# Gate blocks that read weights and tokens in other orders within a hybrid decoder step

## The chip, the cores and the metric

The kernel runs on 1 core of one Trainium2 chip. The metric is the device time of one execution in microseconds (us); lower is better. [...]

## The reference, cut to what matters

One decoder layer for 256 prompt tokens and 8 sample tokens, 264 tokens in all, with a model width of 2048. What bears on this case is the combined projection and its gates:

```python
xn = rmsnorm(x, g_mix)
z = xn @ w_in                                   # 2816 columns of u, v, p, q, then 3 * 2048 gate columns
gates = sigmoid(gate_pre).reshape(bsz, L, 3, D_MODEL)
merged = gates[:, :, 0] * (br_a @ w_br_a) + gates[:, :, 1] * (br_b @ w_br_b) + gates[:, :, 2] * (br_c @ w_br_c)
x = x + merged @ w_o
```

A mixture of 32 experts follows (top 1 of 4 groups, then top 2 of its 8 experts), and a final RMSNorm.

## The kernel before, in words

Dense weights come from memory as *units*: 2048 rows by 128 output columns, 1 MB each, packed on the host so that a partition holds 16 rows of 128 values (`pack_units`, function `put`: row index `j` outside, column `c` inside). The DMA queue of SyncE loads a unit into one of two buffers (`raw`), after VectorE is done with the buffer's previous unit. ScalarE rounds it into `w_hi` (fp32r, line 855), and VectorE writes the rest, `w_lo = raw - w_hi` (line 1152), each in two pieces of eight rows. There are two pairs of `w_hi` and `w_lo`, so TensorE can work on one unit while the next is split.

TensorE takes a unit in `three_products` (lines 1655 to 1666): for each of the 16 row blocks `j` three matmuls into one PSUM bank, `w_hi` with `xn_hi`, `w_hi` with `xn_lo`, and `w_lo` with `xn_hi`. The weight block, 128 by 128, is the stationary operand, and the 264 tokens of row block `j` are streamed past it. A unit is 48 matmuls; each has a weight load of its own, also where two in a row use the same block. In memory, the 128 values of a weight block lie side by side in each partition, and so do the 264 tokens and the 264 results.

The order of work on TensorE is written out by hand. Memory keys and values come first (`first_keys`, `memory`, `values`; the first two stream 256 columns, the last streams 512 weight columns past stationary tokens). Then come 22 units of the projection (`blk`), mixed with attention and pooling. Then there are eight groups of eight units: six gate units, `gates(g, u)` with `u` from 0 to 5, and two branch units, `branches(g)`, that go through the same `three_products`. The unit's parity `u % 2` chooses the buffer and the PSUM bank; ScalarE empties that bank through a sigmoid. The out-projection (16 units) and the router come next, and then eight expert rounds, each of 24 chunks of 2 MB of expert weights.

The first chunks of expert weights are put into the queue during the last of the eight groups (line 609), the next ones in the out-projection, and all others when a buffer of earlier chunks is free.

Of the kernel before, what the change touches and what calls it, by code (L numbers as in the profile page):

```python
# [12 lines left out]
P = 128  # L13
D = 2048
KT = D // P
# [15 lines left out]
SCALE = float(DH) ** -0.5  # L31
CAP = 32
TINY = 2.0 ** -126
EPR = 4
ROUNDS = NX // EPR
CHUNK = 4096
# [7 lines left out]
N_MKV, N_Z, N_GRP = 8, 22, 8  # L44
# [5 lines left out]
GATE_COL = 2816  # L50
# [73 lines left out]
def branch_kernel(nc, io, outs):  # L124
# [5 lines left out]
    with ctx:  # L130
# [3 lines left out]
        def sem(name):  # L134
            return ctx.enter_context(nc.semaphore(name))

        start = -(-nc.sbuf_base // 32) * 32
# [10 lines left out]
        bank = [ctx.enter_context(nc.psum_tensor(f"bank{i}", [P, 512], F32)) for i in range(8)]  # L148

        def view(t, at, *dims):  # L150
            n = 1
            for d in dims:
                n *= d
            v = t[:, at:at + n]
            if len(dims) == 1:
                return v
            names = "abc"[:len(dims)]
            pat = f"p ({' '.join(names)}) -> p {' '.join(names)}"
            return v.rearrange(pat, **dict(zip(names, dims)))
# [68 lines left out]
        def split_part(name, at, n):  # L228
            return nc.alloc_sbuf_tensor_at(name, [P, n], F32R, offset=arena + 4 * at)
# [4 lines left out]
        w_hi = [split_part(f"w_hi{b}", UNIT0 + b * CHUNK, KT * P).rearrange("p (j c) -> p j c", j=KT) for b in range(2)]  # L234
        w_lo = [split_part(f"w_lo{b}", UNIT0 + b * CHUNK + KT * P, KT * P).rearrange("p (j c) -> p j c", j=KT)
                for b in range(2)]
# [7 lines left out]
        xn_hi, br_hi, br_lo, xn_lo = [v.rearrange("p (j t) -> p j t", j=KT) for v in three]  # L244
# [70 lines left out]
        at = 4096  # L315
        combx = view(side, at, 3, NX + EPR)
        comb = combx[:, :, 0:NX].rearrange("p t (g e) -> p t g e", g=NG)
        at += 108
        pos = view(side, at, 3, NX + EPR)
        at += 108  # L320
# [6 lines left out]
        lgb = view(side, at + 576, 36)  # L327
        Pw = side[:, at:at + 384].rearrange("p (t e c) -> p t e c", t=3, e=EPR)
        Pwf = view(side, at, 3, P)
# [8 lines left out]
        xgT = view(side, 0, KT, P)  # L338
        P01 = trunk[:, CHUNK + 3 * D + KT * P:].rearrange("p (t e c) -> p t e c", t=3, e=EPR)
        P01f = view(trunk, CHUNK + 3 * D + KT * P, 3, P)  # L340
# [41 lines left out]
        z_ready, z_done = sem("z_ready"), sem("z_done")  # L382
# [42 lines left out]
        def lo_after(n, g=0):  # L425

            return lo_done, g * (8 * PIECES) + PIECES * (N_MKV + n + 1)
# [307 lines left out]
        def _(pool):  # L735
# [38 lines left out]
            nc.gpsimd.memset(ones, 1.0).then_inc(pool_chain, 1)  # L774
            nc.gpsimd.memset(tie, TINY).then_inc(pool_chain, 1)
            pool.wait_ge(pool_chain, 3)
# [56 lines left out]
            pool.wait_ge(p_step, 3)  # L833
            G.tensor_tensor(Pw, P01, combx[:, :, 0:EPR].unsqueeze(3).to_broadcast([P, 3, EPR, CAP]), ALU.mult).then_inc(p_ready, 1)
            G.tensor_copy(combx[:, :, NX:NX + EPR], combx[:, :, 0:EPR]).then_inc(comb_ok, 1)
# [802 lines left out]
        def _(pe):  # L1638
            mm, tr = nc.tensor.matmul, nc.tensor.transpose

            def aux(job):

                if job >= AUX:
                    pe.wait_ge(aux_done, job - AUX + 1)
                return bank[2 + (job + TURN) % AUX]
# [6 lines left out]

            pe.wait_ge(id_ok, 1)

            def three_products(ps, b, x_hi, x_lo, k0, k1, lo, rows=None):

                for j in range(k0, k1):
                    if j % (KT // PIECES) == 0:
                        pe.wait_ge(lo[0], lo[1] + (j * PIECES // KT + 1 - PIECES))
                    if rows:  # L1660
                        rows(j)
                    n = x_hi.shape[2]
                    mm(ps[:, 0:n], w_hi[b][:, j, :], x_hi[:, j, :], start=j == k0, stop=False)  # L1663
                    mm(ps[:, 0:n], w_hi[b][:, j, :], x_lo[:, j, :], start=False, stop=False)  # L1664
                    ins = mm(ps[:, 0:n], w_lo[b][:, j, :], x_hi[:, j, :], start=False, stop=j == k1 - 1)  # L1665
                return ins

            def in_parts(signal, count):
# [6 lines left out]
            def blk(n):  # L1675

                three_products(z(Z_V + n), n % 2, xn_hi, xn_lo, 0, KT, lo_after(n),
                               in_parts(xn_ready, 4) if n == 0 else None).then_inc(z_ready, 1)

            def memory(n):  # L1680

                three_products(z(n), n % 2, mem_hi, mem_lo, 0, KT, lo_after(n - N_MKV),
                               None).then_inc(z_ready, 1)
# [100 lines left out]
            for t, (t0, cnt) in enumerate(TILES):  # L1784
                for i in range(2):
                    ps, n = aux(A_VN + 2 * t + i), 4 - 2 * i
                    for g in range(n):
                        ins = tr(ps[0:cnt, g * P:(g + 1) * P], vT[:, 4 * i + g, t0:t0 + cnt], ident[:, :])
# [16 lines left out]
            ps = aux(A_ST)  # L1805
            pe.wait_ge(aux_done, A_SS + 1)
            for m in range(2):
                ins = tr(ps[:, m * P:(m + 1) * P], Ps[:, m * P:(m + 1) * P], ident[:, :])
# [15 lines left out]
            ps = aux(A_OT)  # L1824
# [6 lines left out]
            for t in range(2):  # L1831
                for i in range(2):
                    ps, n = aux(A_MX + 2 * t + i), 4 - 2 * i
                    for g in range(n):
                        ins = mm(ps[:, g * P:(g + 1) * P], vN[:, t, (4 * i + g) * P:(4 * i + g + 1) * P], wsT[:, 4 * i + g, :],
                                 start=True, stop=True)
                    ins.then_inc(aux_ready, 1)
            ps = aux(A_MX + 4)
            for g in range(GG):
                ins = tr(ps[:, g * TS:(g + 1) * TS], vN[0:TS, 2, g * P:(g + 1) * P], ident[0:TS, 0:TS])  # L1840
# [20 lines left out]

            def gates(g, u):
                pe.wait_ge(z_done, g * 6 + (Z_G + u - 1))
                three_products(bank[u % 2], u % 2, xn_hi, xn_lo, 0, KT, lo_after(N_Z + u, g)).then_inc(z_ready, 1)

            def branches(g):
                pe.wait_ge(br_split, 3)
                for b in range(2):
# [4 lines left out]
                    ins.then_inc(br_ready, 1)  # L1873

            gates(0, 0)
            pooled()
            for u in range(1, 6):
                gates(0, u)
            branches(0)
            with pe.Fori(1, N_GRP) as g:  # L1880
                for u in range(6):
                    gates(g, u)
                branches(g)
# [25 lines left out]
            for u in range(JOINT):  # L1909
                b, lo = u % 2, lo_after(N_OUT + K_JOINT + u)  # L1910
                for i in range(JOINT):
# [6 lines left out]
                    for jj in range(QUARTER):  # L1918
                        j, at = QUARTER * u + jj, QUARTER * i + jj
# [4 lines left out]
                        ins = mm(joint[:, 0:T], w_lo[b][:, at, :], mg_hi[:, j, :], start=False, stop=j == KT - 1)  # L1924
# [31 lines left out]
            for t in range(3):  # L1956
                ins = mm(bank[7][:, t * LG:(t + 1) * LG], lgT[0:64 + LG, t * P:(t + 1) * P], fold[0:64 + LG, :], start=True, stop=True)
# [5 lines left out]
            ps = bank[6]  # L1963
            mm(ps[:, 0:3 * NX], tri, sel4[:, 0:3 * NX], start=True, stop=False)
            for u in range(2):
                ins = mm(ps[:, (u + 1) * NX:3 * NX].rearrange("p (t x) -> p t x", x=NX), ones,
                         self_[:, u, :].unsqueeze(1).to_broadcast([P, 2 - u, NX]), start=False, stop=u == 1)
# [3 lines left out]
            for u in range(3):  # L1971
                ins = mm(bank[3][:, 0:NX], ones, self_[:, u, :], start=u == 0, stop=u == 2)
# [27 lines left out]
            for jj, (b, signal) in enumerate(((7, first_turned), (2, aux_ready))):  # L2000
                for t in range(3):
                    pe.wait_ge(p_step, t + 1)
                    n = (P, P, KS)[t]
                    ins = mm(bank[b][:, 0:P], xr[0:n, t, jj, :], P01f[0:n, t, :], start=t == 0, stop=t == 2)
# [192 lines left out]
def pack_units(w_mkv, w_in, w_br_a, w_br_b, w_br_c, w_o):  # L2197

    import numpy as np

    out = np.empty((N_UNIT, P, KT, P), np.float32)

    def put(m, cols):
        out[m] = cols.reshape(KT, P, P).transpose(1, 0, 2)

    mkv, win, wo = np.asarray(w_mkv)[0], np.asarray(w_in)[0], np.asarray(w_o)[0]
    branches = np.concatenate([np.asarray(w)[0] for w in (w_br_a, w_br_b, w_br_c)])
    for m in range(NH):
        put(m, mkv[:, m * P:(m + 1) * P])
        rows = mkv[4 * m * P:4 * (m + 1) * P, 512:1024]  # L2210
        out[NH + m] = rows.reshape(4, P, 512).transpose(1, 0, 2).reshape(P, KT, P)
    for n in range(N_Z):
        c0 = Z_COLS[n // 2] + n % 2 * P
        put(N_MKV + n, win[:, c0:c0 + P])
    for g in range(N_GRP):
        for u in range(8):
            c0 = g * CC + u % 2 * P
            put(N_MKV + N_Z + 8 * g + u, branches[:, c0:c0 + P] if u >= 6 else
                win[:, GATE_COL + u // 2 * D + c0:GATE_COL + u // 2 * D + c0 + P])
    for k in range(K_JOINT):  # L2220
        put(N_MKV + N_OUT + k, wo[:, k * P:(k + 1) * P])
    last = wo[:, K_JOINT * P:].reshape(JOINT, QUARTER, P, JOINT, P)
    out[N_MKV + N_OUT + K_JOINT:] = last.transpose(0, 2, 3, 1, 4).reshape(JOINT, P, KT, P)
    return out.reshape(N_UNIT, P, KT * P)
# [88 lines left out]
```

## Time and profile before

| | us |
|---|---|
| time, median of 2 runs | 1585.02 |
| lowest and highest run | 1584.88, 1585.15 |
| the profiled execution's own time | 1583.71 |
| its span, first to last instruction | 1582.0 |
| TensorE busy with matmuls | 1344.8 |
| VectorE busy | 556.0 |
| ScalarE busy | 407.3 |

Busy time of TensorE is modelled: its matmuls overlap each other, so the distance between the starts of two matmuls tells the pace, and not the time shown for one. "PE" is the matmul side of TensorE and "PEld" its weight loads, which run beside the matmuls. SyncE, ScalarE and GpSimd are SP, ACT and POOL, and VectorE is DVE.

### The profile page before, as it was taken

Reading aid. Unit: us, or ns where it says so; the run is one execution under the profiler, and the core shown is the slowest. Engines: PE = TensorE matmul, PEld = TensorE weight load, DVE = VectorE, ACT = ScalarE, POOL = GpSimd, SP = SyncE. Lnnn points to the kernel's source line nnn. Section 1 sums busy time; section 2 is a strip of 40 time slices with the busy share of each in tenths; the row PEclk is TensorE's granted clock in tenths of the full one; section 3 lists DMA queues with packets and bytes.
Section 4 is the critical chain, followed back from the end, with each engine's and each line's share of the span. In section 5 each row is a group of like instructions: output and inputs, shape, how many; then the busy total and the mean of one; then the engine's idle time right before and its main releaser. Section 6 shows DMA issues by size and latency. Waiting matters only on the chain.

```text
span 1582.0 us, 24041 instructions
## 1 busy us (share of the span) xinstructions
PE 1344.8 (85%) x9971; PEld 918.4 (58%) x9971; DVE 556.0 (35%) x898; ACT 407.3 (26%) x623; POOL 20.4 (1%) x54
## 2 busy tenths in 40 slices
PE   9999999999999999999778578488488397497497
PEld 8999999999999999963222232232132132132231
DVE  6657765554555555432112112012012021021024
ACT  7545343333333344322102002002002002002003
POOL 0000000000000000010000000000000000000000
PEclk9999999999999999999989889789789799699699
DMA  9767445545455669799999999999999999999997
GB/s 371 294 264 280 159 160 187 186 160 191 180 186 186 260 234 390 279 393 428 437 434 435 437 427 437 437 427 440 434 427 442 432 427 443 432 425 442 428 428 313
DMA packets 40696, 544.68 MB, mean 344 GB/s; under 512 B 5560, under 2 KB 7736, under 8 KB 13504
## 3 DMA queue, kind: packets, MB, share of 16 engines
q1 hardware_dynamic: 40360, 543.96, 83.6%
q8 instruction: 35, 0.57, 0.1%
q14 instruction: 13, 0.11, 0.0%
q10 hardware_dynamic: 288, 0.04, 0.0%
HBM read 540.30 MB, written 3.68 MB: 344 GB/s over the span
## 4 chain that ended last, share of the span: by engine, by line
PE 62%; DMA 36%; ACT 1%; DVE 1%; issue 0%; SPq 0%; ACTq 0%; DVEq 0%
DMA ring<-in_expert_chunks 36%; PE bank L1663 12%; PE bank L1664 12%; PE bank L1665 12%; PE bank L2132 6%; PE bank L2135 5%; PE bank L1990 3%; PE bank L2049 1%; PE bank L1982 1%; PE bank L2041 1%; PE bank L2125 1%; PE bank L2037 1%; PE bank L1922 1%; PE bank L1924 0%; PE bank L1923 0%
## 5 line engine op out<-in xcount | busy, mean ns | idle before, releaser
L1152 DVE TENSOR_TENSOR w_lo<-ring,w_hi 128x1024 fp32r<-128x1024 f32 x216 | 255.8, 1225 | 224.9 <-ACT w_hi L855 224.3
L1663 PE MATMUL bank<-xn_hi,w_hi 128*128 128x264 f32 x1120 | 318.9, 285 | 0.0
L1664 PE MATMUL bank<-xn_lo,w_hi 128*128 128x264 f32 x1120 | 317.4, 283 | 0.0
L1665 PE MATMUL bank<-xn_hi,w_lo 128*128 128x264 f32 x1120 | 317.1, 283 | 0.0
L855 ACT ACTIVATE w_hi<-ring 128x1024 fp32r<-128x1024 f32 x216 | 217.1, 1052 | 373.5 <-PE bank L1665 319.1
L1663 PEld LDWEIGHTS bank<-xn_hi,w_hi 128*128 128x128 f32 x1120 | 210.9, 188 | 1.5 <-issue 1.4
L1664 PEld LDWEIGHTS bank<-xn_lo,w_hi 128*128 128x128 f32 x1120 | 211.1, 188 | 0.1
L1665 PEld LDWEIGHTS bank<-xn_hi,w_lo 128*128 128x128 f32 x1120 | 210.0, 187 | 0.0
L2132 PE MATMUL bank<-side 128*32 128x512 f32 x1024 | 130.0, 644 | 93.5 <-DMA side<-in_expert_chunks 93.3
L2132 PE MATMUL bank<-ring,side 128*32 128x512 f32 x752 | 102.4, 667 | 92.9 <-DMA ring<-in_expert_chunks 92.9
L1563 DVE TENSOR_SCALAR side<-bank,small 128x128 f32<-128x128 f32 x56 | 19.6, 351 | 373.4 <-PE bank L1990 373.4
L2132 PEld LDWEIGHTS bank<-side 128*32 128x32 f32 x1024 | 30.8, 115 | 163.7 <-DMA side<-in_expert_chunks 97.1
L1990 PEld LDWEIGHTS bank<-trunk,x_all 128*128 128x128 f32 (+1 forms) x672 | 84.2, 201 | 55.9 <-issue 55.9
L1097 ACT ACTIVATE side<-bank 128x512 f32<-128x512 f32 x32 | 19.1, 597 | 331.4 <-PE bank L2135 302.6
L2132 PEld LDWEIGHTS bank<-ring,side 128*32 128x32 f32 x752 | 20.9, 116 | 141.7 <-DMA ring<-in_expert_chunks 94.3
L1092 ACT ACTIVATE side<-bank,small 128x512 f32<-128x512 f32 x8 | 5.5, 687 | 378.1 <-PE bank L2132 378.1
L2135 PE MATMUL bank<-ring,side 128*32 128x512 f32 x704 | 91.2, 642 | 12.9 <-DMA ring<-in_expert_chunks 11.4
L1990 PE MATMUL bank<-trunk,x_all 128*128 128x128 f32 (+1 forms) x672 | 94.7, 293 | 0.0
L2049 PE MATMUL bank<-side 128*128 128x512 f32 x144 | 72.2, 623 | 18.7 <-ACT side L1097 18.7
L1556 DVE TENSOR_TENSOR trunk<-trunk,bank 128x512 f32<-128x512 f32 x48 | 33.0, 687 | 133.2 <-PE bank L2049 133.2
L1663 PE MATMUL bank<-br_hi,w_hi 128*128 128x264 f32 x256 | 72.6, 284 | 0.0
L1664 PE MATMUL bank<-br_lo,w_hi 128*128 128x264 f32 x256 | 72.5, 283 | 0.0
(333 smaller groups left out, 1586.1 us busy)
## 6 DMA issues: line engine op xcount, KB each, us to landing
ring<-in_dense_units SPq DMA_DIRECT2D x108, 1024.0 KB, 4.8
ring<-in_expert_chunks SPq DMA_DIRECT2D x27, 4096.0 KB, 22.0
trunk<-in_expert_chunks SPq DMA_DIRECT2D x13, 4096.0 KB, 35.0
ring<-in_expert_chunks SPq DMA_DIRECT2D x14, 2048.0 KB, 11.9
side<-in_expert_chunks SPq DMA_DIRECT2D x4, 4096.0 KB, 30.2
side<-in_expert_chunks SPq DMA_DIRECT2D x5, 2048.0 KB, 10.9
trunk<-in_expert_chunks SPq DMA_DIRECT2D x5, 2048.0 KB, 16.6
ring<-in_expert_chunks SPq DMA_DIRECT2D x5, 1024.0 KB, 8.4
```

Source lines behind the costliest of these rows:

```text
L855: nc.scalar.activation(w_hi[b][:, js, :], raw[b][:, js, :], ACT.Copy).then_inc(hi_done, 1)
L1097: nc.scalar.activation(y[:, n % 2, :], bank[2 + n][:, :], ACT.Copy).then_inc(y_ready, 1)
L1152: V.tensor_tensor(w_lo[n % 2][:, js, :], raw[n % 2][:, js, :], w_hi[n % 2][:, js, :], ALU.subtract).then_inc(lo_done, 1)
L1556: V.tensor_tensor(xv, xv, like(t, bank[7 - (job + t) % 2][p0:p1, :]), ALU.add).then_inc(aux_done, 1)
L1563: V.tensor_scalar(xgT[:, 2 * q, :], bank[7][:, 0:P], gffnr[:, 2 * q:2 * q + 1], None, ALU.mult).then_inc(even_taken, 1)
L1663: mm(ps[:, 0:n], w_hi[b][:, j, :], x_hi[:, j, :], start=j == k0, stop=False)
L1664: mm(ps[:, 0:n], w_hi[b][:, j, :], x_lo[:, j, :], start=False, stop=False)
L1665: ins = mm(ps[:, 0:n], w_lo[b][:, j, :], x_hi[:, j, :], start=False, stop=j == k1 - 1)
L1990: ins = mm(bank[b][:, 0:P], xr[0:n, t, j, :], P01f[0:n, t, :], start=t == 0, stop=t == 2)
L2049: mm(ps[0:cnt, :], PwT[:, t0:t0 + cnt], y[:, n % 2, :], start=True, stop=True).then_inc(aux_ready, 1)
L2132: ins = mm(bank[c // 8][sl, :], xgT[:, j, sl], weights(c, jj, e, first), start=j == 0, stop=j == KT - 1)
L2135: ins = mm(bank[2 + n][sl, :], hT[:, j, sl], weights(c, jj, e, first), start=j == 0, stop=j == 3)
```

## The change

Gate units read their operands in other orders, set by two new tables that are indexed by the unit's place `u` in its group. The computed values stay the same.

- `GATE_STRIDE`: the stationary weights of a gate unit are packed so that 1, 2, 4 or 8 row blocks are interleaved: with `n` blocks, the 128 values of one block lie `n` values apart in each partition (4 bytes times `n`). Units 0 and 1 of a group stay as they were, units 2 and 3 have a step of 8 bytes, unit 4 of 16 bytes, unit 5 of 32 bytes. The host packs them so; the DMA, ScalarE's and VectorE's splitting go over whole pieces in memory order, as before.
- `GATE_BACK`: units 1 and 3 stream their 264 tokens from the last to the first, and write the 264 results in PSUM from the last to the first.

Branch units, the projection's other units and the out-projection are called without `u`, so they keep step 1 and the forward order.

```diff
+GATE_STRIDE = (1, 1, 2, 2, 4, 8)
+GATE_BACK = (False, True, False, True, False, False)
...
-            def three_products(ps, b, x_hi, x_lo, k0, k1, lo, rows=None):
+            def row(w, j, u):
+                n = GATE_STRIDE[u]
+                if n == 1:
+                    return w[:, j, :]
+                return w.rearrange("p j c -> p (j c)").rearrange("p (a c i) -> p a i c", c=P, i=n)[:, j // n, j % n, :]
+
+            def way(v, u):
+                return v[:, ::-1] if GATE_BACK[u] else v
+
+            def three_products(ps, b, x_hi, x_lo, k0, k1, lo, rows=None, u=0):
...
-                    mm(ps[:, 0:n], w_hi[b][:, j, :], x_hi[:, j, :], start=j == k0, stop=False)
-                    mm(ps[:, 0:n], w_hi[b][:, j, :], x_lo[:, j, :], start=False, stop=False)
-                    ins = mm(ps[:, 0:n], w_lo[b][:, j, :], x_hi[:, j, :], start=False, stop=j == k1 - 1)
+                    mm(way(ps[:, 0:n], u), row(w_hi[b], j, u), way(x_hi[:, j, :], u), start=j == k0, stop=False)
+                    mm(way(ps[:, 0:n], u), row(w_hi[b], j, u), way(x_lo[:, j, :], u), start=False, stop=False)
+                    ins = mm(way(ps[:, 0:n], u), row(w_lo[b], j, u), way(x_hi[:, j, :], u), start=False, stop=j == k1 - 1)
...
-                three_products(bank[u % 2], u % 2, xn_hi, xn_lo, 0, KT, lo_after(N_Z + u, g)).then_inc(z_ready, 1)
+                three_products(bank[u % 2], u % 2, xn_hi, xn_lo, 0, KT, lo_after(N_Z + u, g), None, u).then_inc(z_ready, 1)
...
-    def put(m, cols):
-        out[m] = cols.reshape(KT, P, P).transpose(1, 0, 2)
+    def put(m, cols, n=1):
+        out[m] = cols.reshape(KT // n, n, P, P).transpose(2, 0, 3, 1).reshape(P, KT, P)
...
-                win[:, GATE_COL + u // 2 * D + c0:GATE_COL + u // 2 * D + c0 + P])
+                win[:, GATE_COL + u // 2 * D + c0:GATE_COL + u // 2 * D + c0 + P], GATE_STRIDE[u] if u < 6 else 1)
```

## Rows read from the trace of the kernel before

**Rows 1.** The page: span, busy shares, 40 slices, and shares of the last chain.

```profile
span 1582.0 us, 24041 instructions
PE 1344.8 (85%) x9971; PEld 918.4 (58%) x9971; DVE 556.0 (35%) x898; ACT 407.3 (26%) x623; POOL 20.4 (1%) x54
...
PEclk9999999999999999999989889789789799699699
DMA  9767445545455669799999999999999999999997
...
PE 62%; DMA 36%; ACT 1%; DVE 1%; issue 0%; SPq 0%; ACTq 0%; DVEq 0%
```

**Rows 2.** Windows of one group each: engines' busy us (instructions), clock, DMA share, GB/s.

```profile
core 0: us, PE busy (x) PEld busy (x) DVE busy (x) ACT busy (x) POOL busy (x), PEclk, DMA share, GB/s
296.96:343.36 46.40, 46.40 (x386) 46.40 (x385) 24.10 (x30) 17.72 (x22) 0.00 (x0) 1.00 0.51 180
482.56:528.96 46.40, 46.40 (x387) 46.40 (x385) 24.10 (x30) 17.72 (x22) 0.00 (x0) 1.00 0.49 181
```

**Rows 3.** Waits from 245 to 580 us: us in total, times, longest us.

```profile
ACT w_hi L855 <- PE bank L1665: 199.8, 56, 3.8
DVE w_lo L1152 <- ACT w_hi L855: 157.0, 51, 5.3
ACT w_hi L855 <- DMA ring<-in_dense_units: 8.0, 2, 6.4
```

**Rows 4.** Timeline of PE, 264 columns, a group's start: start us, us, what.

```profile
296.96 0.28 PE L1663 MATMUL bank<-br_hi,w_hi 128*128 128x264 f32 x1
297.08 0.28 PE L1664 MATMUL bank<-br_lo,w_hi 128*128 128x264 f32 x1
...
343.36 0.28 PE L1663 MATMUL bank<-br_hi,w_hi 128*128 128x264 f32 x1
```

**Rows 5.** Timeline of PE, 256 columns, memory keys: first and last of 74.

```profile
19.21 0.28 PE L1664 MATMUL bank<-mem_lo,w_hi 128*128 128x256 f32 x1
...
27.96 0.28 PE L1665 MATMUL bank<-mem_hi,w_lo 128*128 128x256 f32 x1
```

**Rows 6.** Timeline of PE, 512 columns, memory values: first and last of 69.

```profile
36.14 0.39 PE L1700 MATMUL bank<-w_lo,mem_hi 128*128 128x512 f32 x1
...
51.56 0.39 PE L1699 MATMUL bank<-w_hi,mem_lo 128*128 128x512 f32 x1
```

**Rows 7.** Weight loads by line and shape: busy us, mean ns | idle before.

```profile
L1664 PEld LDWEIGHTS bank<-xn_lo,w_hi 128*128 128x128 f32 x1120 | 211.1, 188 | 0.1
L1946 PEld LDWEIGHTS bank<-small,side 128*128 128x128 f32 x12 | 1.5, 191 | 0.4 <-DVE side L1467 0.4
L2028 PEld LDWEIGHTS bank<-side 128*104 128x104 f32 x14 | 2.4, 170 | 3.5 <-issue 3.5
L1752 PEld LDWEIGHTS bank<-x_all,side 128*32 128x32 f32 x128 | 3.4, 110 | 0.5 <-DVE trunk L1278 0.3
L1940 PEld LDWEIGHTS bank<-ident,x_all 128*128 128x128 f32 x48 | 5.3, 143 | 1.7 <-issue 1.7
```

**Rows 8.** Timeline: six loads for one-column matmuls (the load side, then the matmuls).

```profile
678.46 0.75 PEld L1946 LDWEIGHTS bank<-small,side 128*128 128x128 f32 x6
...
678.58 0.72 PE L1946 MATMUL bank<-small,side 128*128 128x1 f32 x6
```

**Rows 9.** VectorE's sums over side: count, min/median/max ns, starts, output<-input shapes.

```profile
L1490 DVE TENSOR_REDUCE side<-side x2: 202/278/354, 682.6 to 684.5; 128x12 f32<-128x48 f32 x1, 128x24 f32<-128x192 f32 x1
...
L1500 DVE TENSOR_REDUCE side<-side x1: 323/323/323, 683.3 to 683.3; 128x24 f32<-128x96 f32 x1
```

**Rows 10.** Windows behind the groups, columns as in Rows 2.

```profile
655.00:680.00 25.00, 25.00 (x205) 22.41 (x203) 8.57 (x15) 5.35 (x8) 0.47 (x1) 1.00 0.83 316
680.00:770.00 90.00, 85.37 (x619) 37.18 (x619) 25.36 (x67) 24.92 (x46) 5.77 (x24) 1.00 1.00 417
770.00:803.00 33.00, 22.67 (x168) 11.64 (x168) 4.09 (x13) 1.88 (x2) 0.00 (x0) 0.84 1.01 437
```

**Rows 11.** The chain that ended last, in order of time: start us, us, what.

```profile
768.88 1.05 PE bank L2125 x16
770.00 33.39 DMA ring<-in_expert_chunks
803.53 1.92 PE bank L2132 x16
```

**Rows 12.** First issues of expert weights: lines 556 and 610, first and last start us.

```profile
L556 SPq DMA_DIRECT2D side<-in_expert_chunks x13: 327/431/703, 534.8 to 700.4; - x13
...
L610 SPq DMA_DIRECT2D side<-in_expert_chunks x1: 432/432/432, 535.3 to 535.3; - x1
```

## The prediction

> **What bounds the kernel now.** I read the page first. TensorE is busy in nearly every slice up to about 680 us at the full clock, and from then on the DMA engines are full [rows 1]. The chain that ended last says the same: 62% of it is TensorE and 36% is DMA, and the hand-over lies at 770 us [rows 1, 11].
>
> The gate units lie in the first part, so the second view was the windows over whole groups. Each group takes 46.40 us, PE is busy in all of it, the clock is 1.00, and the DMA engines are half idle [rows 2]. A group is 8 units of 48 matmuls, 384 in all (the windows count two or three more that overlap their ends), so one step from matmul to matmul is 46.40 / 384 = 0.1208 us. Nobody feeds TensorE late: in this stretch ScalarE waits 199.8 us for TensorE to free a weight buffer, VectorE waits 157.0 us for ScalarE, and only 8.0 us of waiting are for the weights' DMA [rows 3]. So a gate matmul that takes 10 ns more makes the kernel 10 ns longer, unless a later stage gives it back.
>
> No later stage can. Expert loads begin at 534.8 us, in the last group, and are tied to buffers that TensorE frees [rows 12]. From 680 to 770 us the DMA engines are full, and PE is still nearly always busy [rows 10]. If the groups end later, everything behind them starts later by as much; the half-idle DMA engines of the groups have no free buffer to fill ahead. I pass the gates' time on in full.
>
> **What sets the step of 0.1208 us.** Either the streaming of the columns sets it or the load of the weights. The third view was the timeline, for three widths with the same kind of operand:
>
> - 256 columns: 73 steps in 27.96 - 19.21 = 8.75 us, 119.9 ns each [rows 5].
> - 264 columns: 384 steps in 46.40 us, 120.8 ns [rows 4].
> - 512 columns: 68 steps in 51.56 - 36.14 = 15.42 us, 226.8 ns [rows 6].
>
> [...]
>
> The weight load has little room beside that. Where the moving operand has a single column, nothing but the load can set the pace, and there six loads take 0.75 us: less one of 191 ns, five steps in 0.56 us, 112 ns each [rows 7, 8]. Those are plain fp32 operands, while the gates use fp32r. [...] It hides beside a step of 120.8 ns with only 9 ns to spare. That is the heart of the case: a load that becomes slower by a tenth shows in the time.
>
> **The change part by part.**
>
> *Nothing is removed or added in count.* There are 8 groups x 48 matmuls = 384 for each place `u`, and the same DMAs, splits and waits. ScalarE's rounding, VectorE's subtraction and the loads go over the same pieces in memory order, so their costs stay; no wait moves, and the second half of a unit still needs only the second piece, because at most eight row blocks are interleaved. This is worth 0.
>
> *Steps of 16 and 32 bytes (units 4 and 5), 768 matmuls.* No row shows a strided weight load. The nearest strided read is VectorE's sum at line 1500: 96 inputs with a step of eight values take 323 ns. At line 1490, in order, 48 inputs take 202 and 192 take 354 ns [rows 9], so 1.06 ns an input and 96 of them would take 253 ns. The stride cost 70 ns, or 0.73 ns for each input, which makes an input 1.7 times as dear. Lower bound: nothing, if TensorE's load has no such limit. [...] I see no reason for 32 bytes to differ from 16.
>
> [...]
>
> *Steps of 8 bytes (units 2 and 3), 768 matmuls.* No row shows them. [...] I take 0: two neighbours are still close together, and VectorE's row says something only of steps four times as wide.
>
> *Tokens from last to first (units 1 and 3), 768 matmuls.* No row shows a reversed read or a reversed result. [...] I take 0, since each value still lies next to the one before, in SBUF and in PSUM.
>
> *Sum.* The profiled execution took 1583.7 us, 1.7 of them around its span. 1583.7 + 74.8 = 1658.5. The median of the runs is 1.3 us above that execution, so 1660.
>
> **The rivals.**
>
> 1. *Nothing shows: about 1585 us (the other side).* The place is the weight load under the running matmul. [...] It decides at a strided load of about 120 ns: below it nothing changes. For it speaks that all the gates' waits are on the far side of TensorE; against it, that the gates' loads are shown as long as the plain ones.
> 2. *Wide steps cost, but less than double: 1610 to 1640 us.* [...] VectorE's row speaks for it.
> 3. *Steps of 8 bytes cost as well: about 1735 us.* The term counts for four of six units, 2 x 74.8 = 150 us. Against it is only that two values lie close.
> [...]
> 5. *The clock falls in the slow units.* In the stretch from 770 us it was granted 0.84 while PE waited for DMA, but 1.00 from 680 to 770 us, when plain fp32 work ran with far fewer columns a microsecond [rows 10]. [...] I hold it unlikely, since TensorE never stands idle there.
>
> **How the numbers follow.** Wide steps at double: 0.45. Nothing shows: 0.23. Less than double: 0.12. Steps of 8 bytes too: 0.09. Reversal: 0.07. The clock: 0.03. Faster by over 2%: 0.01, as only the 11 ns beside the columns could be won, and most of 1920 changed matmuls would have to lose all of them. The forecast is the first case, 1660, with its own range of 1635 to 1668. For 8 in 10 the range takes in the first three cases, from 1582 to 1680; the dear cases of 1735 and more stay out. A difference of 2% (32 us) is about what a measurement of this kernel can tell from no change. Within it are rival 1 and the low end of rival 2, 0.26 together; slower has 0.73.
>
> **What would show it.** In the changed kernel the six units of a group can be told apart by the timeline. Right would be: steps of 0.121 us in units 0 to 3 and in the branches, about 0.218 us in units 4 and 5, groups of 46.4 + 9.4 = 55.8 us, PE without a gap, ScalarE waiting longer for TensorE, and everything from 581 us on shifted by 75 us with unchanged lengths. Wrong would be: a longer step in units 1 or 3 alone (reversal), in 2 and 3 (steps of 8 bytes), unit 5 dearer than unit 4 (no fixed line), a granted clock below 1.00 in the groups, groups of 46.4 us (hidden), or a shift behind the groups that is smaller than their growth.

## The result

The changed kernel takes 1676.97 us (1676.85 to 1677.09), 92 us more than before; the ratio is 1.0578, 95% interval 1.0561 to 1.0595. The forecast was slower, 1660 us in a range of 1582 to 1680. The sign, the place and the two units that cost time (4 and 5) were as predicted, but the time lies above the likeliest case's own range (1635 to 1668): the weight load of these units was priced too low.

The page of the changed kernel: span, busy shares, the granted clock in 40 slices (the share of TensorE's full clock that was granted, in tenths), and the shares of the last chain.

```profile
span 1675.1 us, 24041 instructions
...
PE 1443.6 (86%) x9971; PEld 1012.8 (60%) x9971; DVE 556.1 (33%) x898; ACT 407.3 (24%) x623; POOL 20.0 (1%) x54
...
PEclk9999999999999999999998978869879789789699
...
PE 70%; DMA 28%; ACT 1%; DVE 1%; issue 0%; SPq 0%; ACTq 0%; DVEq 0%
```

The same instructions as before, as many of each, and VectorE and ScalarE busy as long as before [rows 1]. What grew is TensorE, busy for 1443.6 us after 1344.8.

The next view is the windows over the length of a whole group (first line) and then over the gate units 0 to 5 of a later one; the columns are those of [rows 2].

```profile
372.16:429.95 57.79, 57.79 (x385) 57.79 (x385) 24.12 (x30) 17.72 (x22) 0.00 (x0) 1.00 0.41 145
...
441.56:447.36 5.80, 5.80 (x51) 5.80 (x49) 5.25 (x11) 2.01 (x2) 0.00 (x0) 1.00 0.37 157
447.36:453.16 5.80, 5.80 (x50) 5.80 (x49) 2.82 (x3) 2.29 (x3) 0.00 (x0) 1.00 0.67 213
453.16:459.09 5.93, 5.93 (x50) 5.93 (x49) 2.36 (x2) 2.29 (x3) 0.00 (x0) 1.00 0.53 187
459.09:464.89 5.80, 5.80 (x51) 5.80 (x49) 2.36 (x2) 2.28 (x3) 0.00 (x0) 1.00 0.46 167
464.89:476.13 11.24, 11.24 (x50) 11.24 (x49) 2.36 (x2) 2.28 (x3) 0.00 (x0) 1.00 0.43 172
476.13:487.74 11.61, 11.61 (x49) 11.61 (x49) 2.36 (x2) 2.28 (x3) 0.00 (x0) 1.00 0.26 90
```

A unit is 48 matmuls, so a length divided by 48 is the step. Units 0, 1 and 3 keep 120.8 ns. Unit 2 has 123.5 ns. Unit 4 (16 bytes) takes 234.2 ns and unit 5 (32 bytes) 241.9 ns, about twice as long, at a granted clock of 1.00 like the others. That gives, for 384 matmuls of each place: 384 x 113.4 ns = 43.5 us, 384 x 121.1 = 46.5 us, and 1.1 us for unit 2, 91.1 us in all. A group grows from 46.40 to 57.79 us, and 8 x 11.39 = 91.1 us too.

Nobody feeds TensorE late now either. These are the waits of the changed kernel from 257 to 672 us (us in total, times, longest); ScalarE's wait for TensorE grew from 199.8 us [rows 3] to 282.3:

```profile
ACT w_hi L857 <- PE bank L1678: 282.3, 55, 9.3
DVE w_lo L1154 <- ACT w_hi L857: 242.5, 51, 9.3
```

Behind the groups nothing was given back. These windows lie 91.6 us after those of [rows 10], and the line of the chain under them answers to the 770.00 us of [rows 11]:

```profile
746.60:771.60 25.00, 25.00 (x204) 22.41 (x203) 8.57 (x15) 5.38 (x8) 0.47 (x1) 1.00 0.82 317
771.60:861.60 90.00, 85.37 (x621) 37.18 (x623) 25.33 (x67) 24.91 (x47) 5.75 (x24) 1.00 1.01 417
...
861.57 33.53 DMA ring<-in_expert_chunks
```

Up to there the stages are the same to a few hundredths of a microsecond, moved by 91.6 us.

### The profile page after: what moved, and what is told of

Read it like the earlier page. It is cut to its first block, busy times and chain, and to the rows that moved or that the text cites. A ratio compares the mean times of both kernels' runs of the same rounds, so it can differ in the third digit from the quotient of the medians.

```text
span 1675.1 us, 24041 instructions
## 1 busy us (share of the span) xinstructions
PE 1443.6 (86%) x9971; PEld 1012.8 (60%) x9971; DVE 556.1 (33%) x898; ACT 407.3 (24%) x623; POOL 20.0 (1%) x54
## 4 chain that ended last, share of the span: by engine, by line
PE 70%; DMA 28%; ACT 1%; DVE 1%; issue 0%; SPq 0%; ACTq 0%; DVEq 0%
DMA ring<-in_expert_chunks 28%; PE bank L1676 13%; PE bank L1677 13%; PE bank L1678 13%; PE bank L2148 7%; PE bank L2145 6%; PE bank L2062 4%; PE bank L2003 2%; PE bank L1995 1%; PE bank L2048 1%; ACT side L1099 1%; PE bank L2054 1%; PE bank L2138 0%; PE bank L2050 0%; PE bank L1935 0%
## 5 line engine op out<-in xcount | busy, mean ns | idle before, releaser
L1676 PE MATMUL bank<-xn_hi,w_hi 128*128 128x264 f32 x1120 | 349.9, 312 | 0.0
L1677 PE MATMUL bank<-xn_lo,w_hi 128*128 128x264 f32 x1120 | 348.1, 311 | 0.0
L1678 PE MATMUL bank<-xn_hi,w_lo 128*128 128x264 f32 x1120 | 347.8, 311 | 0.0
L1676 PEld LDWEIGHTS bank<-xn_hi,w_hi 128*128 128x128 f32 x1120 | 250.1, 223 | 1.5 <-issue 1.4
L1677 PEld LDWEIGHTS bank<-xn_lo,w_hi 128*128 128x128 f32 x1120 | 250.5, 224 | 0.1
L1678 PEld LDWEIGHTS bank<-xn_hi,w_lo 128*128 128x128 f32 x1120 | 249.8, 223 | 0.0
L2145 PE MATMUL bank<-ring,side 128*32 128x512 f32 x752 | 102.4, 667 | 88.5 <-DMA ring<-in_expert_chunks 88.5
L2145 PEld LDWEIGHTS bank<-side 128*32 128x32 f32 x1024 | 31.1, 116 | 160.7 <-DMA side<-in_expert_chunks 93.1
L2148 PE MATMUL bank<-ring,side 128*32 128x512 f32 x704 | 95.3, 668 | 15.0 <-DMA ring<-in_expert_chunks 13.3
```

The lines of the kernel that those rows point to most:

```text
L1676: mm(way(ps[:, 0:n], u), row(w_hi[b], j, u), way(x_hi[:, j, :], u), start=j == k0, stop=False)
L1677: mm(way(ps[:, 0:n], u), row(w_hi[b], j, u), way(x_lo[:, j, :], u), start=False, stop=False)
L1678: ins = mm(way(ps[:, 0:n], u), row(w_lo[b], j, u), way(x_hi[:, j, :], u), start=False, stop=j == k1 - 1)
L2145: ins = mm(bank[c // 8][sl, :], xgT[:, j, sl], weights(c, jj, e, first), start=j == 0, stop=j == KT - 1)
L2148: ins = mm(bank[2 + n][sl, :], hT[:, j, sl], weights(c, jj, e, first), start=j == 0, stop=j == 3)
```

## The experiments

Each is an edit of the changed kernel, but for the last, which is one of the kernel before. The diffs of "More distances" and "Sixteen tokens" show `STEP` against "Other distances". Steps are lengths of a unit's window divided by 48, unless something else is said.

### The narrow steps and the reversal without the wide steps

```diff
-GATE_STRIDE = (1, 1, 2, 2, 4, 8)
+GATE_STRIDE = (1, 1, 2, 2, 1, 1)
```

> One part undone: units 4 and 5 are packed side by side again, units 2 and 3 keep their step of 8 bytes, units 1 and 3 stay reversed. If the wide steps alone carry the change, the groups fall back to 46.4 us plus about 0.13 us for unit 2 (its step was 123.6 ns in the changed kernel), and the time is 1586 us, no difference that matters. If reversal or steps of 8 bytes had a share that the wide units hid, it is 1600 us or more.

Measured: 1586.19 us, ratio to the kernel before 1.0009 (0.9999 to 1.0018). One of its groups:

```profile
396.10:442.63 46.53, 46.53 (x386) 46.53 (x385) 24.12 (x30) 17.72 (x22) 0.00 (x0) 1.00 0.52 180
```

46.53 us against 46.40 is the 0.13 us of unit 2. Reversal and steps of 8 bytes together cost 8 x 0.13 = 1 us, which a measurement of the whole cannot tell from nothing.

### The wide steps alone

```diff
-GATE_STRIDE = (1, 1, 2, 2, 4, 8)
-GATE_BACK = (False, True, False, True, False, False)
+GATE_STRIDE = (1, 1, 1, 1, 4, 8)
+GATE_BACK = (False,) * 6
```

> The other part alone: only units 4 and 5 are interleaved (by 4 and by 8), nothing is reversed. If the wide steps alone carry the change: 1676 us, groups of 57.7 us, steps of 234 ns in unit 4 and 242 ns in unit 5. If the parts add to each other: below 1670 us.

Measured: 1674.81 us, ratio 1.0571 (1.0553 to 1.0589), steps of 234.2 and 241.9 ns. One of its groups:

```profile
440.86:498.52 57.66, 57.66 (x386) 57.66 (x385) 24.12 (x30) 17.73 (x22) 0.00 (x0) 1.00 0.41 146
```

The wide steps alone carry the change. They make a group 11.26 us longer, the other edit's group was 0.13 us longer, and together that is the 11.39 us of the changed kernel: the parts don't change each other.

### Half the tokens: what a load costs by itself

```diff
-three_products(bank[u % 2], u % 2, xn_hi, xn_lo, 0, KT, ...)
+three_products(bank[u % 2], u % 2, xn_hi[:, :, 0:P], xn_lo[:, :, 0:P], 0, KT, ...)
```

> The changed kernel, but its gate matmuls stream tokens 0 to 127 alone (128 columns for 264); the gates of all other tokens are left out. Load theory (the weight load alone sets the step of a wide unit): units 4 and 5 stay at 234 and 242 ns, and units 0 to 3 fall to the load's own step, 112 ns by the estimate of the prediction: 1677 - 4 x 384 x 9 ns = 1663 us. Stream theory (a wide load disturbs the token stream, or is disturbed by it, so the step grows with the columns): units 4 and 5 fall by a third or more, to 160 ns or less, and the time is below 1620 us.

Windows over units 0, 2, 4 and 5 of a group, and over the branch unit that follows a pair of wide units:

```profile
441.24:446.55 5.31, 5.31 (x51) 5.31 (x49) 4.76 (x11) 2.01 (x2) 0.00 (x0) 1.00 0.41 173
451.91:457.59 5.68, 5.68 (x50) 5.68 (x50) 2.36 (x2) 2.28 (x3) 0.00 (x0) 1.00 0.53 188
463.25:474.50 11.25, 11.25 (x50) 11.25 (x50) 2.36 (x2) 2.28 (x3) 0.00 (x0) 0.60 0.45 172
474.50:486.00 11.50, 11.50 (x49) 11.50 (x50) 2.36 (x2) 2.28 (x3) 0.00 (x0) 0.50 0.27 91
428.03:435.44 7.41, 7.41 (x49) 7.41 (x50) 2.36 (x2) 2.28 (x3) 0.00 (x0) 0.77 0.33 109
```

With 128 columns the wide units keep their steps, 234.4 and 239.6 ns: the load sets them, not the stream. Unit 0 falls to 110.6 ns (unit 1, not shown, to 111.7), so a load in order does take 111 to 112 ns, as the plain fp32 loads did (112 ns [rows 8]). Steps of 8 bytes take 118.3 ns: they are dearer than in order, but under 264 columns only 2.7 ns of that showed (unit 2 of the changed kernel, 123.5 ns for 120.8).

The run took 1683 us where 1663 were expected, and the clock's column (the third from the end) says why. The clock was granted at 0.60 and 0.50 in the wide units, which stream 128 columns in 234 ns, and at 0.77 in the branch unit behind them, which streams 264 columns: its step rose to 154 ns. Eight such branch units are 13 of the 20 us, and 4 more lie in unit 3 of the last group, where the clock was at 0.53 and a step of 8 bytes took 206 ns.

The wide units themselves did not slow down at half the clock: unit 4 has 234.4 ns here at a mean of 0.60, and 234.2 at 1.00 in the changed kernel. In unit 4 the clock fell on the way; these are its first 9 and its other 39 matmuls, 234 ns each in both:

```profile
463.25:465.36 2.11, 2.11 (x12) 2.11 (x11) 0.82 (x1) 1.91 (x2) 0.00 (x0) 1.00 0.91 384
465.36:474.50 9.14, 9.14 (x40) 9.14 (x41) 1.55 (x2) 0.38 (x2) 0.00 (x0) 0.51 0.34 123
```

That was not expected, and the run with sixteen tokens takes it up.

### Twice the tokens

```diff
+                    if wide and j < KT - 1:
+                        n = 512
+                        hi, lo_x = wide_x[0][:, j * T:j * T + n], wide_x[1][:, j * T:j * T + n]
...
-GATE_BACK = (False, True, False, True, False, False)
+GATE_BACK = (False,) * 6
```

> The changed strides without reversal, and every gate matmul but those of the last row block streams 512 columns for 264; the 248 columns more are not used. Load theory: a load of 234 or 242 ns still outlasts 512 columns (227 ns), so units 4 and 5 stay near 242 ns while units 0 to 3 rise to 227 ns: about 1677 + 4 x 360 x 106 ns = 1830 us. Stream theory: units 4 and 5 double too, to 450 ns or more: about 1980 us.

Measured: 1838 us. Windows over units 0, 4 and 5, then the first matmul of unit 0 and the first of its last three:

```profile
522.15:532.98 10.83, 10.83 (x51) 8.83 (x50) 5.71 (x11) 2.01 (x2) 0.00 (x0) 1.00 0.46 171
565.47:576.82 11.35, 11.35 (x51) 11.35 (x49) 2.36 (x2) 2.28 (x3) 0.00 (x0) 1.00 0.26 92
576.82:588.59 11.77, 11.77 (x50) 11.77 (x49) 2.36 (x2) 2.28 (x3) 0.00 (x0) 1.00 0.23 89
...
522.15 0.40 PE L1681 MATMUL bank<-xn_hi,w_hi 128*128 128x512 f32 x1
...
532.61 0.29 PE L1681 MATMUL bank<-xn_hi,w_hi 128*128 128x264 f32 x1
```

Unit 0 rises to 226 ns with its columns, while the wide units stay at 236 and 245 ns. The load theory holds; the stream theory, which wanted 450 ns, falls. The 226 ns are a mean over 45 matmuls of 512 columns and three of 264. The 45 take 10.46 us, 232 ns each, so under 512 columns a wide load costs only 4 and 13 ns, for 113 and 121 ns under 264 (against 120.8 ns). That it is 232 ns and not the 227 read from [rows 6] makes most of the 8 us above the expected 1830; why it is more is open.

### Other distances

```diff
-GATE_STRIDE = (1, 1, 2, 2, 4, 8)
+STEP = (3, 5, 6, 16, 7, 12)
...
+                return flat[:, at:at + 127 * n + 1:n]
```

> Gate weight loads read 128 values 3, 5, 6, 16, 7 and 12 values apart (units 0 to 5: 12, 20, 24, 64, 28 and 48 bytes), all forward; the units are packed as in the kernel before, so the gates multiply by other weights than they should. Line theory (a load pays when its next value lies in a new line of 16 bytes): step 3 changes the line at 3 of 4 values and lies between the steps of 8 and of 16 bytes, 160 to 220 ns; 5, 6, 7, 12 and 16 all cost what 4 or 8 cost, 234 to 242 ns, so a group is about 72 us and the time about 1790 us. Rival (the cost grows with the distance, as 234 to 242 ns from 16 to 32 bytes may hint): 12 and 16 cost clearly more than 8, 250 ns and over.

Windows over units 0 to 5 (the time of the whole, 2755 us, tells nothing here: with the wrong gates the kernel ran 14283 matmuls for 9971, the others behind the groups):

```profile
516.22:524.59 8.37, 8.37 (x51) 8.37 (x49) 5.71 (x11) 2.01 (x2) 0.00 (x0) 1.00 0.33 115
524.59:535.47 10.88, 10.88 (x49) 10.88 (x49) 2.36 (x2) 2.28 (x3) 0.00 (x0) 1.00 0.47 181
535.47:546.41 10.94, 10.94 (x49) 10.94 (x49) 2.36 (x2) 2.28 (x3) 0.00 (x0) 1.00 0.25 96
546.41:557.11 10.70, 10.70 (x50) 10.70 (x49) 2.36 (x2) 2.28 (x3) 0.00 (x0) 1.00 0.29 98
557.11:568.33 11.22, 11.22 (x49) 11.22 (x49) 2.36 (x2) 2.28 (x3) 0.00 (x0) 1.00 0.27 93
568.33:581.17 12.84, 12.84 (x49) 12.84 (x49) 2.36 (x2) 2.28 (x3) 0.00 (x0) 1.00 0.23 82
```

Step 3 takes 174 ns, right between 118 and 234. Counted in lines of 16 bytes, 128 values touch 64 lines at step 2, 96 at step 3 and 128 from step 4 on. 118.3 / 64, 174.4 / 96 and 234.2 / 128 are 1.85, 1.82 and 1.83 ns: by this estimate the load costs about 1.8 ns for each line. In order there are only 32 lines, which would be 59 ns by the same estimate, and 111 ns were measured (half the tokens), so something else than the lines sets that load. No trace shows a line; 16 bytes is the length that fits these three steps, and others don't: with 8 bytes, step 2 would already cost what 4 costs (118 and 234 ns were measured), and with 32 bytes, step 8 twice as much as 4 (242 and 234 ns).

Steps 5, 6, 16 and 7 take 227, 228, 223 and 234 ns, and step 12 takes 267 ns. Neither theory has this: 16 (223 ns) is cheaper than 4 (234), and 12 dearer than either.

### More distances

```diff
-STEP = (3, 5, 6, 16, 7, 12)
+STEP = (9, 10, 11, 13, 14, 15)
```

> The weight loads of units 0 to 5 read values 9, 10, 11, 13, 14 and 15 apart (36 to 60 bytes); the gates multiply by other weights than they should. [...] Line theory with a fixed part: all six between 223 and 235 ns. Distance theory (the farther the next line, the dearer): rising from 242 ns at 9 to 270 ns and more at 15. Neither: a pattern, with some steps near 223 ns and others near 268 ns; then some distances meet something in the memory that others don't.

Measured in units 0 to 5: 241, 235, 251, 256, 243 and 231 ns. Two of the windows, steps 9 and 13:

```profile
537.30:548.86 11.56, 11.56 (x50) 11.56 (x49) 5.71 (x11) 2.01 (x2) 0.00 (x0) 1.00 0.44 169
572.18:584.46 12.28, 12.28 (x49) 12.28 (x49) 2.36 (x2) 2.28 (x3) 0.00 (x0) 1.00 0.24 85
```

So for steps of 16 bytes and more the same estimate gives a line between 1.74 ns (step 16, 223 / 128) and 2.09 ns (step 12, 267 / 128), neither fixed nor rising with the distance. The pattern has its peak at 12 (267 ns) and is low near 5 (227) and 16 (223). What lies behind it stays open. The places where the blocks start differ between the steps too; at step 12 they made no difference, 267 ns before with starts 128 bytes apart and 267 ns in the next run with 32.

### Sixteen tokens: the load at half the clock

```diff
-three_products(bank[u % 2], u % 2, xn_hi, xn_lo, 0, KT, ...)
+three_products(bank[u % 2], u % 2, xn_hi[:, :, 0:16], xn_lo[:, :, 0:16], 0, KT, ...)
...
-STEP = (3, 5, 6, 16, 7, 12)
+STEP = (4, 8, 12, 16, 2, 1)
```

> The weight loads of units 0 to 5 read values 4, 8, 12, 16, 2 and 1 apart, and each gate matmul streams only 16 tokens (the gates of the others are left out, and the gates multiply by other weights), so that next to nothing runs beside a load. [...] The granted clock should fall in the groups as it did with 128 tokens; if the loads went by that clock, all of them would double.

Windows over units 0 to 5:

```profile
532.00:543.15 11.15, 11.15 (x51) 11.15 (x49) 5.71 (x11) 2.00 (x2) 0.00 (x0) 0.73 0.48 176
543.15:554.58 11.43, 11.43 (x50) 11.43 (x50) 2.36 (x2) 2.28 (x3) 0.00 (x0) 0.50 0.26 92
554.58:567.40 12.82, 12.82 (x50) 12.82 (x50) 2.36 (x2) 2.28 (x3) 0.00 (x0) 0.50 0.22 82
567.40:577.80 10.40, 10.40 (x49) 10.40 (x50) 2.36 (x2) 2.28 (x3) 0.00 (x0) 0.50 0.30 101
577.80:588.04 10.24, 10.24 (x49) 10.24 (x50) 2.36 (x2) 2.28 (x3) 0.00 (x0) 0.50 0.30 102
588.04:598.28 10.24, 10.24 (x49) 10.24 (x50) 2.36 (x2) 2.28 (x3) 0.00 (x0) 0.50 0.29 102
```

Steps 4, 8, 12 and 16 take 232, 238, 267 and 217 ns, 0 to 6 ns less than beside 264 columns (234, 242, 267 and 223). So nearly all of a wide step belongs to the load and not to the stream. And at a granted clock of 0.50, steps 2 and 1 both take 213.3 ns, where they took 118.3 and 110.6 at 1.00 with half the tokens. The load in order takes 1.93 times as long at half the clock; the wide loads don't: step 8 has 238 ns at 0.50 and 242 at 1.00 (changed kernel), step 12 has 267 at both, and with half the tokens step 4 had 234 ns at 1.00 and at 0.51. Up to step 4 the loads fit two limits, of which the larger one decides: one that goes by the clock (111 ns measured at 1.00, 213 ns at 0.50), and the lines at an estimated 1.8 ns each (59 ns for 32 lines, and 118, 174 and 234 ns as measured for 64, 96 and 128). That the lines don't go by the clock is shown for 128 lines alone; step 2, with 64, took the same 213.3 ns as step 1.

### The order of the tokens, and which buffer

```diff
-GATE_STRIDE = (1, 1, 2, 2, 4, 8)
-GATE_BACK = (False, True, False, True, False, False)
+GATE_STRIDE = (2, 2, 2, 2, 4, 4)
+GATE_BACK = (False, False, True, True, True, False)
```

> Strides 2, 2, 2, 2, 4, 4 and reversal in units 2, 3 and 4: each buffer once forward and once reversed at a step of 8 bytes. In the changed kernel unit 2 (forward, first buffer) took 123.6 ns and unit 3 (reversed, second buffer) 120.8 ns. If the buffer's place makes the difference: units 0 and 2 at 123.6 ns, 1 and 3 at 120.8 ns. If the order of the tokens does: units 0 and 1 at 123.6 ns, 2 and 3 at 120.8 ns. Units 4 and 5 at 234 ns both, reversed or not. Time about 1585 + 8 x 2 x 48 x 113 ns = 1672 us.

Measured: 1675.6 us. Windows over units 0 to 3:

```profile
439.78:445.66 5.88, 5.88 (x50) 5.88 (x49) 5.33 (x11) 2.01 (x2) 0.00 (x0) 1.00 0.36 150
445.66:451.56 5.90, 5.90 (x51) 5.90 (x50) 2.74 (x3) 2.29 (x3) 0.00 (x0) 1.00 0.68 218
451.56:457.35 5.79, 5.79 (x50) 5.79 (x49) 2.36 (x2) 2.28 (x3) 0.00 (x0) 1.00 0.48 166
457.35:463.15 5.80, 5.80 (x50) 5.80 (x49) 2.36 (x2) 2.28 (x3) 0.00 (x0) 1.00 0.52 184
```

Forward 122.5 and 122.9 ns, reversed 120.6 and 120.8 ns, in either buffer: the order of the tokens and results makes the difference of 2 ns, not the buffer. Unit 2, forward at 123.5 ns in the changed kernel and reversed at 120.6 ns here, says the same for one place. A load of 118.3 ns (half the tokens) sits close under the 120.8 ns of a step in order; why reversal frees these 2 ns is not shown. Units 4 (reversed) and 5 (forward) both have 234 ns.

### Steps in the token stream

```diff
+TOKEN_STEP = (2, 1, 4, 1, 8, 3)
+RESULT_STEP = (1, -1, 1, 1, 1, 1)
...
+                        hi, lo_x = [v[:, j * T:j * T + 255 * k + 1:k] for v in wide_x]
+                        out = ps[:, 0:256][:, ::r]
```

> Weights in order everywhere. Gate matmuls stream 256 values of the token rows that lie 2, 1, 4, 1, 8 and 3 values apart (units 0 to 5; row blocks whose span would run past the end are read in order), and unit 1 writes its 256 results from last to first while its tokens go forward. The gates of the 8 sample tokens are left out, and units 0, 2, 4 and 5 gate by other tokens. [...] Results in reverse alone: 120 ns, as the reversed units of the changed kernel.

Windows over units 1 (results reversed) and 3 (everything in order), then rows of the timeline, two in unit 0 (step 2; three matmuls lie between them) and two in unit 4 (step 8; six lie between them):

```profile
470.42:476.10 5.68, 5.68 (x51) 5.68 (x50) 2.36 (x2) 2.29 (x3) 0.00 (x0) 1.00 0.16 29
486.24:491.92 5.68, 5.68 (x50) 5.68 (x49) 2.36 (x2) 2.28 (x3) 0.00 (x0) 1.00 0.16 23
...
461.79 0.41 PE L1673 MATMUL bank<-xn_hi,w_hi 128*128 128x256 f32 x1
...
462.71 0.41 PE L1674 MATMUL bank<-xn_lo,w_hi 128*128 128x256 f32 x1
...
492.78 0.40 PE L1674 MATMUL bank<-xn_lo,w_hi 128*128 128x256 f32 x1
...
494.31 0.40 PE L1675 MATMUL bank<-xn_hi,w_lo 128*128 128x256 f32 x1
```

Reversed results alone cost nothing: 118.3 ns both. But a wider step in the token stream is dear from step 2 on: four matmuls in 0.92 us are 230 ns each for step 2, seven in 1.53 us are 219 for step 8, and by the same reading it is 229 for step 3 and 233 for 4. So the stream doesn't follow what the weight loads did (118, 174 and 234 ns for steps 2, 3 and 4). It takes 219 to 233 ns for 256 values, against 118.3 in order, as soon as neighbours are no longer side by side, and hardly changes with more distance. Why is not shown.

## Why the prediction was right, and where it was not

- **What bounds the groups, and the full passing-on**: right. PE has no gap in any group, and what lies between them and 861 us moved by 91.6 us unchanged.
- **The load under the step, with 9 ns to spare**: right. The load in order is 111 ns by itself (half the tokens), as plain fp32 had said with 112 [rows 8], against a step of 120.8 ns. Rival 1 (nothing shows) needed a strided load of less than about 120 ns; 234 and 242 were measured.
- **Steps of 16 and 32 bytes, the term that was mis-sized**: 74.8 us were forecast, 90.0 came (43.5 + 46.5). The 74.8 us are 97.4 ns more for each of 768 matmuls, a step of 218 ns; no run shows this term, and the changed kernel showed 234 and 242 ns in its place. The step was the author's estimate, about twice the load in order. The runs show no such tie: the load in order goes from 111 to 213 ns when the granted clock falls to 0.50, and the wide load keeps its 234 ns at 0.51, so it was luck that 218 came out near 234. That 1677 us is still inside 1582 to 1680 is luck as well: the likeliest case's own range ended at 1668, and the 12 us above that had no reason of their own. The row of VectorE was read as a ratio (1.7 times). Read as a time, 1.06 + 0.73 = 1.79 ns for each value at a step of 32 bytes [rows 9], it would have given an estimate of 128 x 1.79 = 229 ns, 108 ns above the step of 120.8, and 768 x 108 ns = 83 us. That the two engines meet the same limit is suggested by that closeness and not shown.
- **No difference between 16 and 32 bytes**: wrong by 7.7 ns a matmul, 3 us in all, and one of the prediction's own signs of being wrong. The distance has a pattern of its own, 217 to 268 ns from step 4 to 16, and its cause is open.
- **Steps of 8 bytes free**: right in the time, but not because the load stays as it was. It does become slower, 118 ns for 111, and stays just under the stream; it costs 1.1 us in all in forward order. That two neighbours are still close together held for the weight loads, 118 ns against 174 and 234 for steps of 12 and 16 bytes. It did not hold for the token stream, where a step of 8 bytes took 230 ns for 118.3.
- **Reversal free**: right for tokens and results together (120.8 ns in units 1 and 3) and for results alone (118.3 ns); tokens alone were not run.
- **The clock**: it did not fall in the groups of the changed kernel (1.00 in all windows above). Where it fell (half the tokens), the price came at another place than the slow units: the wide loads kept their 234 and 240 ns, and the branch units behind them paid, 154 ns for 120.8.
- **What is left**: the terms give 91.1 us; the medians differ by 92.0 and the spans by 93.1. The last 1.5 us came in the expert rounds. That is no more than single executions of one kernel differ by: 13 of the kernel before lay between 1583.64 and 1585.97 us.

## What to carry to other kernels

Count the lines of 16 bytes that a weight load touches (16 bytes is the length that fits the steps of 8, 12 and 16 bytes here): 128 columns of fp32r weights (4 bytes each) cost the larger of 111 ns (at a granted clock of 1.00; 213 ns at 0.50) and an estimated 1.8 ns a line (1.74 to 2.09 ns from step 4 on). Beside 264 columns, steps of up to 8 bytes hid but for 0 to 3 ns (120.6 to 123.5 ns for 120.8), steps of 12 bytes and more didn't (174 to 267 ns), and 512 columns hid most of a wide load (236 and 245 ns for 232). Interleave weights if the packing wants it, but not the streamed operand, for which a step of 8 bytes already doubled the time (230 ns for 118.3). Tokens and results that both ran backwards cost nothing (120.8 ns in units 1 and 3); weights were never read backwards. When a row of another engine stands in for a missing price, carry over its time for an element and not its ratio: here the time gives 229 ns and the ratio 1.7 x 112 = 190, where 234 and 242 were measured.

## What was not expected of the hardware

- A wide load keeps its time when the granted clock halves (234 ns at 1.00 and at 0.51 within one unit), while a load in order goes from 111 ns at 1.00 to 213 ns at 0.50.
- The cost of a wide load depends on the distance without rising with it: 217 to 223 ns at 64 bytes, 234 at 16, 267 at 48.
- The token stream at steps of 8, 12, 16 and 32 bytes costs 230, 229, 233 and 219 ns for 256 values: nearly one price, against 118.3 ns in order.
- Steps of 8 bytes in the weights leave 2 ns more to pay when tokens and results go forward (122.5 and 122.9 ns) than when they go backwards (120.6 and 120.8).
